# State-space layer: its weight-only part computed during the preceding layer's second MLP projections, and no identity products behind the norms' statistics

### Which function is being tuned?

```
xp = layer_norm(DN_ALPHA * xp + mp, ln_mix_g[i], ln_mix_b[i])
xp = layer_norm(DN_ALPHA * xp + sq_relu_mlp(xp, mlp_w1[i], mlp_w2[i]), ln_ffn_g[i], ln_ffn_b[i])
```

```
mag = jnp.exp(dt * ar)
abar_re, abar_im = mag * jnp.cos(dt * ai), mag * jnp.sin(dt * ai)
bbar_re = z_re[..., None] * br - z_im[..., None] * bi
bbar_im = z_re[..., None] * bi + z_im[..., None] * br
...
y = jnp.einsum('nlgp,gkp->nlgk', hr, c_re) - jnp.einsum('nlgp,gkp->nlgk', hi, c_im)
g = jax.nn.gelu(y + d_skip * x)
val, gate = jnp.split(g @ w_glu + b_glu, 2, axis=-1)
out = val * jax.nn.sigmoid(gate)
```

### What was edited?

Between the norms' statistics and the next stage the 18 identity products are gone, at all seven norms.

For the state-space layer, everything that depends on weights alone moves into the MLP of layer 1 (`feeds_s5(ln)` marks its last norm). During the eight second projections of the first half DVE makes, ahead of each residual, the angles (m = 0), powers (1), two small tables (2), two of eight rotation blocks each (3 to 6) and `bb_` (7); ACT makes the exponentials and sines and stores the rotation blocks to memory. During those of the second half DVE makes P and Q of block m and ACT stores them. In the state-space stage they are loaded into double buffers, P two blocks ahead, Q and rotations two blocks ahead. In the norm in between, ACT writes `xp` in place of `xh`, POOL makes no `xl`, and the regrouping of the first half starts inside the norm. The DVE loop holds `states(k)` alone, and `block_kernels(0)` stands ahead of `block_inputs(0)`. Two buffers (`keep`) are gone from the setup. New places for the tables share space with what is idle at the time; those lines are left out here.

```
@@ stats (PE) @@
             means(2, lw[:, 2 + (KT - 1) % 2, :], False).then_inc(stats_ready, 1)
-            if ln < 2 * L - 1:
-                for _ in range(18):
-                    pe.matmul(lp[:, 0, 0:P], ident[:], ident[:], start=True, stop=True)
@@ finish_norm (ACT) @@
+                if feeds_s5(ln):
+                    act.activation(xp[:, m], row[:, 0:NP_].rearrange("p (b j) -> p j b", j=BLK), ACT.Identity, bias=shift
+                                   ).then_inc(xp_ready, 1)
+                elif not last:
                     act.activation(xh[:, m, :], row, ACT.Identity, bias=shift).then_inc(xh_ready, 1)
                 act.activation(x[:, m, :], row, ACT.Identity, bias=shift).then_inc(x_ready, 1)
+                if feeds_s5(ln) and m == 3:
+                    regroup_out(0)
+                    p_turned(0, 0)
+                if feeds_s5(ln) and m == 5:
+                    regroup_in(0)
+                    p_turned(0, 1)
+                    for load in (load_p, load_rot, load_q):
+                        load(1)
...
+        def load_p(k):
+            act.wait_ge(pq_stored[k % 2], 32 * (k // 2 + 1))
+            if k >= 2:
+                act.wait_ge(bd_ready, k - 1)
+            act.dma_start(pn2[:, k % 2, :], p_dram[k]).then_inc(p_loaded[k % 2], 16)
...
+        def ahead_of_s5_pq(m):
+            if m == 0:
+                act.wait_ge(bb_built, 1)
+                act.dma_start(s5s, I["s5_s"]).then_inc(s5_loaded, 16)
+            act.wait_ge(p_built, 4 * (m + 1))
+            act.dma_start(p_dram[m], p_built_in(m)).then_inc(pq_stored[m % 2], 16)
+            act.wait_ge(q_built, 4 * (m + 1))
+            act.dma_start(q_dram[m], q_built_in(m)).then_inc(pq_stored[m % 2], 16)
@@ state-space stage, ACT @@
+                regroup_out(1)
                 act.wait_ge(x_ready, 16 * y["i"])
-                act.wait_ge(chunk_done, c0)
...
+                for b in range(2):
+                    act.wait_ge(pq_stored[b], 32 * KT // 2)
                 for t in range(4):
...
+                load_p(2)
+                p_turned(1, 0)
+                p_turned(1, 1)
+                load_p(3)
+                regroup_in(1)
...
                     gelu(k)
                     if k + 2 < KT:
-                        turned_out(k + 2)
+                        load_rot(k + 2)
+                        load_q(k + 2)
+                        p_turned(k + 2, 0)
+                        p_turned(k + 2, 1)
+                    if k + 4 < KT:
+                        load_p(k + 4)
@@ second projections of the MLP, ACT @@
                         squares(ln + 1, tile_out, t1 + m + 1, m)
+                        if feeds_s5(ln + 1):
+                            ahead_of_s5_pq(m)
+            if feeds_s5(ln + 1):
+                for load in (load_p, load_rot, load_q):
+                    load(0)
             finish_norm(ln + 1, y, y["i"] == L - 1)
@@ DVE @@
+        def build_rot(k):
...
+            mul(out[:, 0], hi[0], lo[0])
+            mul(tmp[0], hi[1], lo[1])
+            mul(out[:, 1], hi[0], lo[1])
+            mul(tmp[1], hi[1], lo[0])
+            link.wait()
+            link.mark(dve.tensor_tensor(out[:, 0], out[:, 0], tmp[0], ALU.subtract))
+            dve.tensor_tensor(out[:, 1], out[:, 1], tmp[1], ALU.add).then_inc(rot_built, 1)
...
+        def ahead_of_s5(half, m, c1):
+            if half == 0:
+                if m == 0:
+                    s5_angles()
+                if m == 1:
+                    s5_steps()
+                if m == 2:
+                    s5_tables()
+                if 3 <= m < 7:
+                    build_rot(2 * m - 6)
+                    build_rot(2 * m - 5)
+                if m == 7:
+                    build_bb()
+                return
+            if m == 0:
+                dve.wait_ge(chunk_done, c1)
+                link.mark(dve.memset(xhf[:, 0:2 * D], 0.0))
+                link.step(dve.memset(xlf[:, 0:5 * D // 2], 0.0))
+            if m >= 2:
+                dve.wait_ge(pq_stored[m % 2], 32 * (m // 2))
+            products(m, bb_, 0, 4, (ALU.subtract, ALU.add), p_view(p_built_in(m)), p_built)
+            products(m, cc_, 0, 5, (ALU.add, ALU.subtract), q_view(q_built_in(m)), q_built)
+            if m == 6:
+                dve.wait_ge(s5_loaded, 16 * 6)
+                cmul([s5n[:, a] for a in range(2)], [s5s[:, a] for a in range(2)],
+                     [a.unsqueeze(2).to_broadcast([P, S5T, NS]) for a in (abr, abi)], temps(S5T, NS, ptemp))
...
                 for k in range(KT):
                     states(k)
-                    if k + 2 < KT:
-                        build_p(k + 2)
-                    if k + 1 < KT:
-                        build_q(k + 1)
...
                 for m in range(KT):
+                    if feeds_s5(ln + 1):
+                        ahead_of_s5(half, m, y["cm"] + 32 * half + HHALF)
                     residual(y["cm"] + 32 * half + HHALF + 2 * m + 1, t1 + HHALF + m, m, ("first", "second")[half])
@@ PE @@
                 turn_inputs(0)
+                block_kernels(0)
                 block_inputs(0)
-                block_kernels(0)
                 turn_inputs(1)
```

More of the change, by code:

```diff
@@ L520, in _ @@
                         square_sum(ln + 1, m)
-            if y["i"] < L - 1:
-                split(x, 8 * (3 * y["i"] + 3), made=8 * (ln + 1))
+            if y["i"] < L - 1 and not feeds_s5(ln + 1):
+                split(x, splits(y["i"], 3), made=8 * (ln + 1))
     @block.scalar
@@ L1016, in _ @@
                 c1, t1 = c1 + HHALF, t1 + HHALF
-                if half == 0:
+                if half == 0 and feeds_s5(ln + 1):
+                    for c in range(2 * KT):
+                        high_at(c1 + c + AHEAD)
+                        ahead_of_s5(c)
+                elif half == 0:
                     with act.Fori(0, 4) as i:
@@ new lines, in build_bb @@
+        def build_bb():
+            dve.wait_ge(rot_built, KT)
+            zb_ = [a.unsqueeze(2).to_broadcast([P, S5T, 16]) for a in (zr, zi)]
+            tmp = temps(S5T, 16)
+            mul(bb_[:, 0], zb_[0], braw[:, 0])
+            mul(bb_[:, 1], zb_[0], braw[:, 1])
+            mul(tmp[0], zb_[1], braw[:, 1])
+            mul(tmp[1], zb_[1], braw[:, 0])
+            link.wait()
+            link.mark(dve.tensor_tensor(bb_[:, 0], bb_[:, 0], tmp[0], ALU.subtract))
+            dve.tensor_tensor(bb_[:, 1], bb_[:, 1], tmp[1], ALU.add).then_inc(bb_built, 1)
+            link.wait()
+            dve.wait_ge(bb_built, 1)
+            for a in range(3):
+                dve.wait_ge(rot_stored[a], 16 * ((KT - 1 - a) // 3 + 1))
@@ new lines, in products @@
+        def products(k, src, lo, n, signs, out, done):
+            tk = slice(4 * k, 4 * k + 4)
+            tmp = [ptemp[:, q, 0:8 * n * 16].rearrange("p (a t q c) -> p a t q c", a=2, t=4, c=16) for q in range(2)]
+            for a in range(2):
+                for b in range(2):
+                    mul(tmp[a][:, b], apow[:, a, tk, lo:lo + n].unsqueeze(3).to_broadcast([P, 4, n, 16]),
+                        src[:, b, tk].unsqueeze(2).to_broadcast([P, 4, n, 16]))
+            link.wait()
+            for g in range(2):
+                f = slice(64 * g, 64 * g + 64)
+                for a in range(2):
+                    dve.tensor_tensor(out[f, :, a, :, 16 * g:16 * g + 16], tmp[0][f, a], tmp[1][f, 1 - a], signs[a]
+                                      ).then_inc(done, 1)
+            dve.wait_ge(done, 4 * (k + 1))
@@ L1323, in _ @@
[L1323 to L1327, removed]
-                link.step(dve.tensor_scalar(turns, th, 1 / (2 * math.pi), ROUND, ALU.mult, ALU.add))
-                link.step(dve.tensor_scalar(turns, turns, ROUND, None, ALU.subtract))
-                link.step(dve.scalar_tensor_tensor(si, turns, -TURN_HI, th, ALU.mult, ALU.add))
@@ L1961, in _ @@
             else:
[L1962 removed]
+                pair(tail, ttail, splits(y["i"], 1), (KT - 1,) if y["kind"] == 0 else range(KT))
                 for m in range(2, KT):
```

407 lines of the change are left out of this document (220 added, 187 removed).

### What did one profiled run look like?

The page is one execution under the profiler, slowest core; times in us unless marked ns, Lnnn a source line. Parts: engine busy times, 40 slices in busy tenths (PEclk is TensorE's granted clock), DMA queues, the critical chain, the costliest instruction groups (busy, mean ns, idle before and its releaser), DMA issues. The chain is left out here.

```text
span 3172.3 us, 55411 instructions
## 1 busy us (share of the span) xinstructions
PE 2914.1 (92%) x22548; PEld 2815.1 (89%) x22548; DVE 1476.5 (47%) x2162; ACT 1051.6 (33%) x1620; POOL 1048.5 (33%) x548
## 2 busy tenths in 40 slices
PE   7999799999899999999962679999999998999997
PEld 7999799999869999999962568999999998899997
DVE  4545455061328333714329954733526555372342
ACT  4554342122331333312241233422226454342222
POOL 2000164445522216544440015544440000554442
PEclk9989899999998889999985679999999999899999
DMA  4222123232344331322322012222323222122221
GB/s 141 82 69 76 36 82 99 93 92 87 105 80 140 128 113 54 95 92 92 93 73 54 27 41 80 82 92 92 93 80 100 82 76 75 61 80 93 87 92 67
DMA packets 118304, 267.56 MB, mean 84 GB/s; under 512 B 10274, under 2 KB 57890, under 8 KB 118018
## 3 DMA queue, kind: packets, MB, share of 16 engines
q1 hardware_dynamic: 56592, 206.10, 20.6%
q10 hardware_dynamic: 56434, 41.41, 4.9%
q0 software_dynamic: 5120, 17.83, 1.5%
HBM read 242.24 MB, written 23.07 MB: 84 GB/s over the span
## 5 line engine op out<-in xcount | busy, mean ns | idle before, releaser
L1527 PE MATMUL lp<-xh,wh 128*128 128x260 f32 x3712 | 1081.1, 291 | 12.3 <-POOL wl L394 4.9
L394 POOL TENSOR_TENSOR wl<-raw,wh 128x1024 fp32r<-128x1024 f32 x325 | 803.3, 2473 | 858.3 <-ACT wh L533 565.4
L1529 PE MATMUL lp<-xh,wl 128*128 128x260 f32 x3712 | 1063.7, 287 | 0.0
L1528 PE MATMUL lp<-xl,wh 128*128 128x260 f32 x3712 | 1061.5, 286 | 0.0
L1527 PEld LDWEIGHTS lp<-xh,wh 128*128 128x128 f32 x3712 | 715.8, 193 | 32.9 <-issue 20.5
L1528 PEld LDWEIGHTS lp<-xl,wh 128*128 128x128 f32 x3712 | 715.2, 193 | 0.4
L1529 PEld LDWEIGHTS lp<-xh,wl 128*128 128x128 f32 x3712 | 714.6, 193 | 0.0
L1529 PE MATMUL lp<-hh,wl 128*128 128x260 f32 x2048 | 578.6, 283 | 0.0
L1527 PE MATMUL lp<-hh,wh 128*128 128x260 f32 x2048 | 578.3, 282 | 0.0
L1528 PE MATMUL lp<-hl,wh 128*128 128x260 f32 x2048 | 576.7, 282 | 0.0
L1527 PEld LDWEIGHTS lp<-hh,wh 128*128 128x128 f32 x2048 | 385.5, 188 | 0.0
(11 more groups left out here) (344 smaller groups left out, 3654.5 us busy)
## 6 DMA issues: line engine op xcount, KB each, us to landing
raw<-in_wstream SPq DMA_DIRECT2D x389, 512.0 KB, 3.5
s<-in_s_in ACTq DMA_DIRECT2D x16, 512.0 KB, 5.6
out_hg_s<-s ACTq DMA_DIRECT2D x16, 512.0 KB, 3.3
pg<-in_kpages POOLq DMA_DIRECT2D x16, 512.0 KB, 4.7
pg<-in_vpages POOLq DMA_DIRECT2D x16, 512.0 KB, 5.3
bias_rows<-bsm ACTq DMA_DIRECT2D x1, 2560.0 KB
x<-in_xT ACTq DMA_DIRECT2D x4, 520.0 KB, 7.8
out_kT<-r ACTq DMA_DIRECT2D x1, 2080.0 KB, 7.0
```

Of the source, the lines that this page charges most:

```text
L394: pool.tensor_tensor(wl[:, s, :], raw[:, r_, :], wh[:, s, :].bitcast(F32), ALU.subtract).then_inc(w_low, 1)
L1527: pe.matmul(bank(T, half), wh[:, slot, w], hi[:, k0 + k, t], start=first, stop=False)
L1528: pe.matmul(bank(T, half), wh[:, slot, w], lo[:, k0 + k, t], start=False, stop=False)
L1529: ins = pe.matmul(bank(T, half), wl[:, slot, w], hi[:, k0 + k, t], start=False, stop=last)
```

### How fast was the old version?

| | us |
|---|---|
| runs of the kernel (3): median, lowest, highest | 3161.78, 3157.08, 3167.73 |
| the profiled execution: device time, span | 3174.09, 3172.3 |
| busy in the span: PE, PEld, DVE, ACT, POOL | 2914.1, 2815.1, 1476.5, 1051.6, 1048.5 |

### What happened to the run time?

Faster: a run takes 3.3% less time than it did.

The changed kernel takes **3053.3 us** (median of 4 runs, 3046.3 to 3062.0) against 3159.4 for the kernel before in the same comparison: a ratio of 0.9665, 95% interval 0.9635 to 0.9694. Forecast were 3078 and a gain of 84 us; the gain is 106. The time lies outside the forecast's own range of 3060 to 3093 and inside the wide one of 3042 to 3118. The profiled execution took 3046.3 us (span 3044.6).

The account below looks back on a forecast made before the run. PE was taken to bound layer 1's MLP and DVE the state-space stage (226 us). Sum: -57 - 52.5 + 22 + 2 + 1.5 = -84 us, so 3161.8 - 84 = 3078; own range 3060 to 3093, wide range 3042 to 3118.

Parts of the forecast that it names:

- Start of the stage: State-space stage before its loop: DVE's table building goes, ACT's list is late next; 57 us less (52 to 62).
- The loop: Loop over eight blocks in the state-space stage: DVE's turn is `states` alone, 105 us against 157.6, 52.5 us less.
- the 12.0 us for `states`: DVE's turn in the state-space loop, read from the trace of the kernel before: `states` alone takes 12.0 us.
- addition of 0.7 a turn for half-clock stretches: State-space loop: 0.7 us a turn on top of DVE's 12.0, for PE at half clock now and then.
- The second half of the MLP: Layer 1's MLP, where DVE builds P and Q beside POOL: tiles of 14.1 us, 22 us lost.
- Full exclusion: Second half of layer 1's MLP: DVE and POOL never run together, 14.1 us a tile, last residual 25 us late.
- The first half: Layer 1's MLP, where DVE builds rotations and tables: last residual 8 us late, 2 us lost (0 to 5).
- Identity products: Taking them out after the norms: PE restarts at half clock, mostly taken up by waits for rows; 1.5 us lost (0 to 18).
- The rival without blocking: Layer 1's MLP: DVE's products slip between POOL's operations, so the losses of 22 and 2 go; 3054 us, chance 0.17.
- The loop at half clock: Rival for the state-space loop: PE's clock stays low and its 16 us a turn bind, 128 instead of 105; 3101, chance 0.17.
- Starved weights: Rival for layer 1's MLP: the new stores starve the weight stream, making the kernel slower; 3165 us or more, chance 0.04.

### Why was the prediction right, and where its sizes were off?

Its steps held in kind: the time fell by the start and by the loop, the MLP paid for it as forecast, and the rest is small. The sizes, as measured:

- **Start of the stage**, forecast -57: from the end of the statistics to the first `states` 89.5 us became 29.25, **-60.2**. ACT's list was what was late, as forecast. In it an `xp` takes 1.2 us instead of 1.01, the regrouping loads 1.95 for four instead of 2.8, and of the 2.3 us for five issues ahead of the norm 0.9 are seen. The rows that show its length:

```profile
1635.25 1.22 ACT L625 ACTIVATE mixC<-lw,lnp 128x512 f32<-128x512 f32 x1 [0.91 <-DVE lw L1227]
...
1646.00 1.95 ACTq L651 DMA_DIRECT2D xr<-s_xs  x4
...
1655.38 0.25 ACT L1019 ACTIVATE xr<-x 32x64 f32<-32x64 f32 x1
```

- **The loop**, forecast -52.5: 157.6 became 94.4, **-63.2**, the largest error. The mis-sized term is the 12.0 us for `states`. That row had POOL's split in it. The kernel before's own trace shows it, on DVE a copy of 8 columns that takes 1.39 us here,

```profile
1791.22 1.39 DVE L1464 COPY s5f<-hb 128x8 f32<-128x8 f32 x1
```

  and 0.17 in the turns without a split, the first two of that same trace,

```profile
1732.42 0.17 DVE L1464 COPY s5f<-hb 128x8 f32<-128x8 f32 x1
```

  and on POOL, beside the slow copy:

```profile
1790.87 1.71 POOL L489 TENSOR_TENSOR xl<-mixC,xh 128x520 fp32r<-128x520 f32 x1 [19.04 <-ACT xh L946]
```

  Without it `states` is 10.8 us: 10.78 and 10.77 in those first two turns (the first from 1721.72 to 1732.50) and 12.0 from the third on. The second and the third turn have the same table of rotations and the same DMA share, 0.08, so neither of these makes the difference. The right term could be read before the change was built. In the changed kernel 10.8 is the turn from 1693.77 to 1704.54. My addition of 0.7 a turn for half-clock stretches was too much as well: ahead of the last turn, which has a split on its last addition, only the second is longer, 12.37, with 0.94 us of waiting for PE and 0.45 for Q's load, the one place where DVE waits for a load in the loop. So DVE sets the turn, as forecast, and PE (outputs, kernels, turned P, inputs at full clock) waits 1.15 us in each for the end of `states`. The clock was 0.50 in the first turn, 0.81 in the second and 1.00 from the third to the seventh.

- **The second half of the MLP**, forecast +22: the statistics came **23.5** later (24.4 by ACT's square, which has ACT's issues ahead of it). The forecast tile was 14.1 us and is 13.65, and the last residual is 22.4 us late. Clearing the areas took 4.4 us, for which I had 5 (the 0.69 us for 512 columns that I named would give 6.2). Full exclusion was nearly right. It is a little less than full: 6.4 us of POOL's in a tile cost DVE 5.55 (6.98 - 1.43), as DVE's multiplications slip in one by one between POOL's operations. The Trainium skill (SBUF — State Buffer, "SBUF: two separate sides") says that the shared port pair is held for a whole instruction and that a DVE operation with two inputs in SBUF, or one in a two-port mode, needs it. These rows and the 2.02 us addition beside POOL agree, and so does the untouched rotation, which has one operand in PSUM. The copy above has one input and waited all the same; no run shows in which mode it ran.

- **The first half**, forecast +2: PE is busy 91.5 of 92 us while the tables are built, so 0.5 at most, and that is within the 23.5. The last residual there came 5.2 us late and not 8, less than the hidden chunk of 5.7 us after which PE wants its bank.

- **Identity products**, forecast +1.5: 0. The clock fell as forecast, and the waits for rows took up all of the loss. The Trainium skill (TensorE: Matmul & The Clock Gate, "HAM oscillation") prices a restart at half rate at half of the cold time. The trace agrees for PE alone, 22 products for 40 in 5 us at 0.50; no run's time shows it, as in these norms PE waits for the rows of DVE and ACT.

By one mark throughout, ACT's square, the start is -61.1, the loop -63.2, layer 1's MLP +24.4, and -2.6 lie in the end of the state-space stage and in the stages behind: -102.5 where I had -84. Of the 24.6 us between 3078 and 3053.3, these are 18.5; the rest is the medians (before 2.4 lower in the later comparison, the gain 3.6 above the trace's).

**A warning.** The rival without blocking had 3054, and the time came out at 3053. By the time alone that rival is the better theory. Its mechanism is refuted by every row of the MLP: residuals 13.65 us apart, and the two runs that moved the work of POOL. That the time fell on it is luck: my errors in the loop (10.7 us) and at the start (3 to 4) made up most of what it would have saved, small terms and the spread of the medians the rest.

The loop at half clock (3101) fell by the clock and by turns of 10.8 us. Starved weights (3165) fell by PE's waits in that half, none of which is for weights: all are for DVE, and the two longest, 9.1 and 4.8 us, stand ahead of the statistics.

### What carries over to other kernels?

Before work is moved under another engine's cover, ask what else runs there on the engine that it may shut out: here the time was nearly the sum of both lists, not the longer one (5.55 of POOL's 6.4 us in a tile were added to DVE's), and it paid to give DVE both. A duration read from a trace holds for the neighbours it had there; look for the same instruction beside an idle neighbour before it is carried over to a new order. A helper that keeps an engine's clock up was worth nothing here, where that engine waits for its input anyway.

### What had not been expected of the hardware

The clock that was granted to PE differs from run to run in the same code. In the first 100 us the kernel before had 0.93,

```profile
0.00:100.00 100.00, 83.17 (x605) 80.53 (x606) 46.08 (x76) 46.06 (x77) 18.43 (x22) 0.93 0.38 123
```

and the same kernel without identity products 1.00:

```profile
0.00:100.00 100.00, 83.30 (x663) 81.13 (x664) 51.30 (x86) 51.24 (x85) 18.44 (x22) 1.00 0.40 128
```

By ACT's square the first mixer ended at 434.0 us in one and 412.9 in the other. Over all profiled runs it ended between 412.9 and 434.0, layer 1's mixer took 427.8 to 437.9 and layer 3's 402 to 412.5, without order among the variants. The clock goes with it: in the first mixer it was 0.91 where that took 434.0 us and 0.95 where it took 412.9, and PE's busy time, 397.7 and 376.8 us, accounts for all 21. The MLPs of the other layers repeat to 1.5 us. So in this kernel a gain of a few us is read from the stage it lies in, not from the whole time. What decides the clock in a mixer was not tried.
